# Loading scale rows ahead of shift rows for the last two K groups of a float32 encoder layer's first pass

**Profile.** How to read it: one execution, slowest core, us unless ns; L and a number is a source line. 1 busy time by engine, 2 the same in 40 slices (tenths; PEclk the granted TensorE clock), 3 DMA queues, 4 the chain that set the end, 5 groups by cost and what they waited for, 6 DMA issues and landing times.

```text
span 1354.9 us, 19994 instructions
## 1 busy us (share of the span) xinstructions
PE 1281.4 (95%) x7300; PEld 1107.6 (82%) x7300; DVE 966.4 (71%) x1253; ACT 577.9 (43%) x835; POOL 120.9 (9%) x208
## 2 busy tenths in 40 slices
PE   1989999999998999989999999999999999999996
PEld 1877988898887777878888888888888888888885
DVE  5767589988988886577798888665666566645556
ACT  1000544454434535446454545554555553333342
POOL 5332111201100100000000010000000000000000
PEclk9899999999999999999999999999999999999999
DMA  9999978866755756636788886555555557655552
GB/s 352 385 385 388 318 259 272 301 210 232 276 194 182 251 178 255 218 123 194 241 276 268 284 297 206 187 185 187 187 184 190 183 185 266 236 195 192 196 191 106
DMA packets 143197, 318.95 MB, mean 235 GB/s; under 512 B 12222, under 2 KB 19744, under 8 KB 142240
## 3 DMA queue, kind: packets, MB, share of 16 engines
q1 hardware_dynamic: 114672, 213.23, 46.8%
q0 software_dynamic: 28464, 104.89, 21.7%
HBM read 315.98 MB, written 2.10 MB: 235 GB/s over the span
## 4 chain that ended last, share of the span: by engine, by line
PE 75%; DVE 12%; DMA 8%; issue 2%; ACT 2%; POOL 0%; SPq 0%; DVEq 0%; POOLq 0%; ACTq 0%
PE M L1561 42%; PE G L1561 32%; DMA MODA<-in_w_mod_dram 6%; DVE ACC L948 4%; DVE WLO L929 2%; DMA RAW<-in_w_in_dram 1%; DMA MODR<-in_w_mod_dram 1%; ACT WHI L571 1%; PE M L1863 0%; PE M L1753 0%; DVE SM L1241 0%; DVE WLO L925 0%; DVE X L1338 0%; POOL MODR L505 0%; PE M L1998 0%
## 5 line engine op out<-in xcount | busy, mean ns | idle before, releaser
L929 DVE TENSOR_TENSOR WLO<-RAW,WHI 128x1024 fp32r<-128x1024 f32 x180 | 219.0, 1222 | 152.3 <-ACT WHI L571 151.7
L1561 PE MATMUL G<-HH,WHI 128*128 128x512 f32 (+2 forms) x1376 | 308.4, 345 | 0.4 <-ACT WHI L571 0.4
L933 DVE TENSOR_TENSOR WLO<-RAW,WHI 128x1024 fp32r<-128x1024 f32 x174 | 212.0, 1222 | 112.1 <-ACT WHI L577 112.1
L571 ACT ACTIVATE WHI<-RAW 128x1024 fp32r<-128x1024 f32 x180 | 189.6, 1058 | 193.5 <-PE M L1561 125.8
L577 ACT ACTIVATE WHI<-RAW 128x1024 fp32r<-128x1024 f32 x174 | 183.3, 1057 | 164.6 <-PE G L1561 94.0
L1561 PEld LDWEIGHTS G<-HH,WHI 128*128 128x128 f32 (+1 forms) x1376 | 230.5, 189 | 27.1 <-issue 3.7
L1561 PE MATMUL G<-HH,WLO 128*128 128x256 f32 (+1 forms) x1040 | 193.3, 283 | 0.0
L1561 PE MATMUL M<-HH,WHI 128*128 128x512 f32 x704 | 176.3, 392 | 0.0
L1561 PEld LDWEIGHTS G<-HH,WLO 128*128 128x128 f32 (+1 forms) x1040 | 159.4, 190 | 6.9
L948 DVE SCALAR_TENSOR_TENSOR ACC<-MODR,SM,ACC 128x1024 f32<-128x1024 f32 x118 | 150.7, 1277 | 12.6 <-DMA MODR<-in_w_mod_dram 10.5
L1561 PE MATMUL G<-WHI,HH 128*128 128x512 f32 x448 | 150.0, 400 | 0.0
(11 more groups left out here) (306 smaller groups left out, 1404.6 us busy)
## 6 DMA issues: line engine op xcount, KB each, us to landing
RAW<-in_w_up_dram SPq DMA_DIRECT2D x176, 512.0 KB, 4.2
MODR<-in_w_mod_dram POOLq DMA_DIRECT2D x160, 512.0 KB, 6.0
RAW<-in_w_in_dram SPq DMA_DIRECT2D x88, 512.0 KB, 6.6
RAW<-in_w_down_dram SPq DMA_DIRECT2D x88, 512.0 KB, 4.4
MODA<-in_w_mod_dram POOLq DMA_DIRECT2D x32, 512.0 KB, 13.5
RAW<-in_w_out_dram SPq DMA_DIRECT2D x32, 512.0 KB, 4.6
X<-in_x_dram SPq DMA_DIRECT2D x2, 1024.0 KB, 8.3
XR<-in_x_dram POOLq DMA_DIRECT2D x2, 1024.0 KB, 6.2
```

The source lines that it names most:

```text
L571: act.activation(split_weights(n)[0], RAW[:, s, :, :], ACT.Copy).then_inc(hi_done, 1)
L929: dve.tensor_tensor(low, RAW[:, s, :, :], high.bitcast(f32), ALU.subtract).then_inc(lo_done, 1)
L933: dve.tensor_tensor(WLO[:, s, :, :], RAW[:, s, :, :], WHI[:, s, :, :].bitcast(f32), ALU.subtract).then_inc(lo_done, 1)
L1561: return pe.matmul(out_, l, r, start=start, stop=stop, skip_group_check=True)
```

**Old kernel.**

| | before |
|---|---|
| median of 3 runs | 1361.64 us (1359.17 to 1362.4) |
| profiled execution, its own time | 1356.59 us |
| its span | 1354.9 us |
| TensorE busy | 1281.4 us (95%) |
| VectorE busy | 966.4 us (71%) |
| ScalarE busy | 577.9 us (43%) |
| memory read | 315.98 MB, 235 GB/s over the span |
| traffic in the first four of 40 slices (135.5 us) | 352, 385, 385, 388 GB/s |

**Task.**

```python
c_act = jax.nn.silu(c)
mod = c_act @ w_mod[l] + b_mod[l]                      # (1, 6 * 2048)
sh1, sc1, gt1, sh2, sc2, gt2 = jnp.split(mod, 6, axis=-1)
h = x * (1.0 + sc1) + sh1
proj = h @ w_in[l]                                     # 2048 rows (K) of weights
p_a, p_b, p_c, p_d = _split(proj, (A_COLS, B_COLS, C_COLS, D_COLS))
...
# group A (RWKV-7), on p_a:
p = p + (_shift_right(p) - p) * mu                     # mix with the token before
r, k, v, wl, al, gl = _split(p, A_SPLITS)
```

**Patch.** For K groups 2 and 3 (`SHIFT_LATE` = 2) the 16 loads of a part are regrouped: the first eight hold the scale columns of two row sets each, the last eight the shift columns. After the first eight, TensorE sums the scale columns (`late_part(m, 1)`), and VectorE multiplies the four x tiles by them (`scaled`). After the last eight, TensorE sums the shift columns and VectorE adds them to the tiles (`shifted`).

The order of the chunks in all groups becomes value, value, key, key, receptance, receptance, low-rank. In groups 2 and 3 the value chunks are multiplied by the scaled tiles without shift. Their weights go to a buffer of their own, `VRAW`; VectorE adds up weight rows times shift in `VACC` (`value_shift`), TensorE sums that over the partitions, and the sum enters as a bias when the value block is taken out of PSUM; the first token gets a correction. The setup steps of the RWKV stage move by one or two chunks accordingly.

```diff
...
     g, i = divmod(n, GROUP_CHUNKS)
     if g < GROUPS:
-        b = [K_BLOCK, K_BLOCK, LORA, R_BLOCK, R_BLOCK, V_BLOCK, V_BLOCK][i]
-        return (b, 4 * g, 4) if b == LORA else (b, 4 * g + 2 * (i in (1, 4, 6)), 2)
+        b = [V_BLOCK, V_BLOCK, K_BLOCK, K_BLOCK, R_BLOCK, R_BLOCK, LORA][i]
+        return (b, 4 * g, 4) if b == LORA else (b, 4 * g + 2 * (i % 2), 2)
     if n < 4 * CH_IN:
         return QI_BLOCK, 4 * (n - GROUPS * GROUP_CHUNKS), 4
     b, j = divmod(n, CH_IN)
     return b, 2 * j, 2
-DONE_IN = {23: K_BLOCK, 24: LORA, 26: R_BLOCK, 28: V_BLOCK, 32: QI_BLOCK} | \
+DONE_IN = {25: K_BLOCK, 26: V_BLOCK, 27: R_BLOCK, 28: LORA, 32: QI_BLOCK} | \
           {CH_IN * (b + 1): b for b in range(4, N_IN_BLOCKS)}
 DONE_AT = {b: n for n, b in DONE_IN.items()}
-MIXED = {K_BLOCK: 0, LORA: 4, R_BLOCK: 6, V_BLOCK: 10}
+MIXED = {K_BLOCK: 0, V_BLOCK: 4, R_BLOCK: 8, LORA: 12}
+SHIFT_LATE = 2
 EARLY = [10, 14]
...
-SETUP = {(23, 1): "squares", (24, 1): "norms", (26, 0): "lora gates", (25, 0): "inverse", (25, 1): "widen", (26, 1): "spread",
+SETUP = {(24, 1): "value shift", (25, 1): "squares", (26, 1): "norms", (27, 0): "inverse", (27, 1): "widen",
+         (28, 0): "lora gates", (28, 1): "spread",
          (29, 1): "lora", (30, 1): "cumulate", (31, 1): "hats", (32, 0): "masks"}
 RW_FROM = 33
 RW_TO = RW_FROM + UNITS * len(RW) // 2
...
     FHI = sb("FHI", [P, FT, T], 80, f32r)
     FLO = sb("FLO", [P, FT, T], 80 + FT, f32r)
+    VRAW, VACC = sb("VRAW", [P, 2 * (GROUPS - SHIFT_LATE), 2, 512], 32), sb("VACC", [P, GW], 176)
     MODR, MODA = sb("MODR", [P, RING, MOD_W], 80), sb("MODA", [P, FIRST_RING - RING, MOD_W], 156)
     ACC = sb("ACC", [P, 2, MOD_W], 96)
     PA = sb("PA", [P, 14, T], 104)
...
                 s, lap = q % RING, 4 * KT // FIRST_RING + (q - 4 * KT) // RING
             return s, (MODR[:, s, :] if s < RING else MODA[:, s - RING, :]), 16 * (lap + 1)
+        def first_raw(n):
+
+            g, i = divmod(n, GROUP_CHUNKS)
+            if SHIFT_LATE <= g < GROUPS and i < 2:
+                return VRAW[:, 2 * (g - SHIFT_LATE) + i, :, :]
+            return RAW[:, n % RING, :, :]
+
         def pair(b):
             if b == V_BLOCK:
                 return M[0], M[1]
...
                 if n >= RING:
                     sp.wait_ge(w_used if n - RING < WHOLE else lo_done, n - RING + 1)
                 if n == FIRST_CHUNKS:
-                    sp.wait_ge(mod_done, 4 * KT - 4)
+                    sp.wait_ge(mod_done, 3 * KT + 5)
+                if n == FIRST_CHUNKS + 3:
+                    sp.wait_ge(mod_done, 4 * KT - 5)
                 if n == WHOLE - 1:
                     sp.dma_start(W2A2[0:64, :], rwkv_w2[0]).then_inc(w2_in, 16)
                     sp.dma_start(W2A2[64:128, :], rwkv_a2[0]).then_inc(w2_in, 16)
...
                 if q >= FIRST_RING:
                     pool.wait_ge(mod_done, q - FIRST_RING + 1)
                 s, buf, _ = mod_slot(q)
-                pool.dma_start(buf.rearrange("p (s n) -> p s n", s=2),
-                               wm6[:, t, 0:2, m * 512:(m + 1) * 512]).then_inc(mod_in[s], 16)
+                if m < SHIFT_LATE:
+                    src = wm6[:, t, 0:2, m * 512:(m + 1) * 512]
+                else:
+                    src = wm6[:, 2 * (t % 8):2 * (t % 8) + 2, 1 - t // 8, m * 512:(m + 1) * 512]
+                pool.dma_start(buf.rearrange("p (s n) -> p s n", s=2), src).then_inc(mod_in[s], 16)
             def parts(first, last, turn):
                 with pool.Fori(first, last) as m:
...
                 if kt and kt % 4 == 0:
                     for n in range((kt // 4 - 1) * GROUP_CHUNKS, kt // 4 * GROUP_CHUNKS):
                         split_hi(n + AHEAD)
-                act.wait_ge(h_new, kt + 1)
+                if kt < 4 * SHIFT_LATE:
+                    act.wait_ge(h_new, kt + 1)
+                else:
+                    act.wait_ge(h_sh, kt + 1 - 4 * SHIFT_LATE)
                 act.activation(HHI[:, kt, :], XT[:, kt, :], ACT.Copy).then_inc(h_hi, 1)
             def evac_in(b):
...
                 act.wait_ge(w_used, DONE_AT[b])
                 banks = pair(b)
                 if b in A_TILES:
+                    if b == V_BLOCK:
+                        act.wait_ge(v_col, 1)
                     for i in range(2 * len(banks)):
                         j = A_TILES[b] + i
-                        act.activation(PA[:, j, :], banks[i // 2][:, (i % 2) * T:(i % 2) * T + T],
-                                       ACT.Copy, scale=OMU[:, j:j + 1]).then_inc(mixed, 1)
+                        src = banks[i // 2][:, (i % 2) * T:(i % 2) * T + T]
+                        if b == V_BLOCK:
+                            ins = act.activation(PA[:, j, :], src, ACT.Identity, scale=OMU[:, j:j + 1], bias=VSH[:, i:i + 1])
+                        else:
+                            ins = act.activation(PA[:, j, :], src, ACT.Copy, scale=OMU[:, j:j + 1])
+                        ins.then_inc(mixed, 1)
                     return
                 e = evac[b % 2]
                 if b == QI_BLOCK:
...
                 dve.tensor_tensor(WLO[:, s, :, :], RAW[:, s, :, :], WHI[:, s, :, :].bitcast(f32),
                                   ALU.subtract).then_inc(lo_done, 1)
+            def late_add(m, t, w):
+
+                shift, j = divmod(t, 8)
+                a = ACC[:, m % 2, shift * 512:(shift + 1) * 512]
+                for k in range(2):
+                    src, ck = w[:, k * 512:(k + 1) * 512], CC[:, 2 * j + k:2 * j + k + 1]
+                    if j == 0 and k == 0:
+                        dve.wait_ge(mod_sum, m - 1)
+                        mark(dve.tensor_scalar(a, src, ck, None, ALU.mult))
+                        settle()
+                        continue
+                    if k == 0:
+                        dve.wait_ge(mod_done, m * KT + t)
+                    ins = dve.scalar_tensor_tensor(a, src, ck, a, ALU.mult, ALU.add)
+                    if k == 0:
+                        mark(ins)
+                        settle()
+                ins.then_inc(mod_done, 1)
+
             def mod_add(m, t):
                 q = m * KT + t
                 s, w, landed = mod_slot(q)
                 dve.wait_ge(mod_in[s], landed)
+                if SHIFT_LATE <= m < GROUPS:
+                    late_add(m, t, w)
+                    return
                 a, ck = ACC[:, m % 2, :], CC[:, t:t + 1]
                 if t == 0:
                     if m >= 2:
...
                 dve.tensor_scalar(XT[:, kt, :], XT[:, kt, :], MC[:, SC1 + kt:SC1 + kt + 1],
                                   MC[:, SH1 + kt:SH1 + kt + 1], ALU.mult, ALU.add).then_inc(h_new, 1)
-            for g in range(GROUPS):
+            for g in range(SHIFT_LATE):
                 mod_add(g + 1, 0)
                 mod_cols(g)
                 dve.wait_ge(mod_col, g + 1)
...
                 mod_add(g + 1, 1)
                 for kt in range(4 * g, 4 * g + 4):
                     h_split(kt, 0)
-                if g == 0:
-                    for n in range(AHEAD):
-                        split_lo(n)
+                for t in range(MODS_BESIDE_H, KT if g < SHIFT_LATE - 1 else 8):
+                    mod_add(g + 1, t)
+
+            def scaled(g):
+                dve.wait_ge(sc_sum, g - SHIFT_LATE + 1)
+                at = slice(SC1 + 4 * g, SC1 + 4 * g + 4)
+                dve.tensor_tensor(MC[:, at], M[3][:, 4:8], BMC[:, at], ALU.add).then_inc(sc_col, 1)
+                dve.wait_ge(sc_col, g - SHIFT_LATE + 1)
+                for kt in range(4 * g, 4 * g + 4):
+                    dve.tensor_scalar(XT[:, kt, :], XT[:, kt, :], MC[:, SC1 + kt:SC1 + kt + 1], None, ALU.mult).then_inc(h_new, 1)
+
+            def shifted(g):
+                dve.wait_ge(mod_sum, g + 1)
+                at = slice(SH1 + 4 * g, SH1 + 4 * g + 4)
+                dve.tensor_tensor(MC[:, at], M[3][:, 0:4], BMC[:, at], ALU.add).then_inc(mod_col, 1)
+                dve.wait_ge(mod_col, g + 1)
+                dve.wait_ge(w_used, g * GROUP_CHUNKS + 2)
+                for kt in range(4 * g, 4 * g + 4):
+                    dve.tensor_scalar(XT[:, kt, :], XT[:, kt, :], MC[:, SH1 + kt:SH1 + kt + 1], None, ALU.add).then_inc(h_sh, 1)
+
+            def value_shift(g):
+                for i in range(4):
+                    w = first_raw(g * GROUP_CHUNKS + i // 2)[:, i % 2, :]
+                    ck = MC[:, SH1 + 4 * g + i:SH1 + 4 * g + i + 1]
+                    settle()
+                    if g == SHIFT_LATE and i == 0:
+                        ins = dve.tensor_scalar(VACC[:, :], w, ck, None, ALU.mult)
+                    else:
+                        ins = dve.scalar_tensor_tensor(VACC[:, :], w, ck, VACC[:, :], ALU.mult, ALU.add)
+                    if g == GROUPS - 1 and i == 3:
+                        ins.then_inc(v_acc, 1)
+                    else:
+                        mark(ins)
+
+            for g in range(SHIFT_LATE, GROUPS):
+                mod_add(g, 8)
+                scaled(g)
```

(75 more changed lines are left out.)

**Outcome.** Slower: a run takes 1.5% more time than it did.

| | before | after |
|---|---|---|
| median | 1361.64 us (5 runs, 1354.73 to 1364.61) | 1382.28 us (5 runs, 1375.01 to 1384.63) |
| ratio to before | | 1.0150, 95% interval 1.0128 to 1.0172 |
| profiled execution (span) | 1356.59 (1354.9) | 1375.01 (1373.3) |

The kernel became 20.6 us slower. The profiled executions differ by 18.4 us of span, and 16.0 us of that have come about when the split blocks start, at the end of the first pass. Single executions differ by several us (the profiled one after is the fastest of its five), so sizes are taken from medians and the order of events from the traces.

The account below looks back on a forecast made before the run. Loads at the bandwidth limit and TensorE's program order were to bind in turn. Split blocks at 164.5 against 161.98, plus spread matmul (1.95 us) and some stall, made 5 us later, mostly kept: 1366.5 us, range 1360.5 to 1371.5.

Parts of the forecast that it names:

- the late additions: VectorE, groups 2 and 3: adding seven loads after the scale half, 1.28 us each plus a second settle, about 9.7 us.
- the way from those keys to the split blocks: TensorE, end of group 3: keys near 144.5, five chunks 17.3 us, norm and value sums 2.5, split blocks at 164.5.
- What was forecast behind the start of the split blocks: End of the first pass: spread matmul, 1.95 us, and some stall; with the later split blocks, together 5 us later.
- The scale sum comes only behind group 1, and loads stand idle in the ring: Part 2: ninth load added at 82.82-84.10, TensorE in group 1 until about 97; VectorE waits, seven loads stand idle.
- Seven loads added afterwards, about 9.7 us; keys of group 2 near 112: Group 2: late additions of about 9.7 us against 7.1 us of value chunks; keys near 112, not 102.9.
- Group 2 ends near 130, keys of group 3 near 144.5: Five chunks end group 2 near 130, against 128.8; group 3: scale sum 131, adds to 142.4, keys near 144.5.
- From the keys of group 3 to the split blocks 17.3 us of chunks and 2.5 of sums: TensorE, end of group 3: five chunks, then norm and value sums; split blocks at 164.5, against 161.98.
- the stall: Behind the split blocks' start: some stall, since the receptance bank must be emptied with only one chunk between.
- The spread matmul comes behind the split blocks: End of the first pass: this matmul, 1.95 us, done before the split blocks until now, comes behind them.
- Most of it stays to the end: Rest of the kernel: TensorE is 95% busy afterwards, so most of the 5 us stays.
- Five chunks instead of seven behind the last load, 1356.5 us: Rival, last group: if group 2 ends sooner and loads set the shift, 1356.5 us; chance of faster 0.13.

**Why the prediction was right in direction and wrong in size.**

The prediction said 1366.5 us, 1360.5 to 1371.5, most likely slower. It was 1382.28: slower, but by 20.6 us, where about 5 had been forecast.

The main cause is the one that the prediction named: VectorE takes its list in order, and the scale columns of a late group stand in it ahead of the group's seven shift loads, while TensorE makes the sum for them only behind the chunks of the group before. VectorE waited 14.20 us in group 2, then made 14 half-width additions in 11.3 us against 7.1 us of value chunks, and TensorE waited 4.59 us for them; group 3 repeated the additions and the 4.59 us. Two removals show it. With TensorE's scale sum of group 2 two chunks earlier the kernel took 1368.98 us (1.0044 to 1.0082 of before); with half of the additions left out and the order kept it took 1368.69 (1.0040 to 1.0101); with both, 1364.15 (1.0009 to 1.0041). Each alone gives back about 13.5 us of the 20.6 and both together 18.1, so the two overlap: part of the loss needs both the wait and work behind it that is longer than what covers it. The traces agree: the split blocks start at 177.95 us after the change, and at 170.1, 168.0 and 164.0 in these three runs, against 162.0 before.

What failed is the size of two terms. The split blocks were to start at 164.5 us (the terms themselves add up to 164.3) and started at 177.95, 13.5 us later. First, the late additions were priced as if full-width, at 9.7 us for seven loads, and took 11.3 in each group; with the low clock behind the wait this brought the keys of group 3 5.9 us later than forecast. Second, the way from those keys to the split blocks was priced at 19.8 us, with every chunk at full clock and no wait among them, and took 27.6, so 7.8 us more. What was forecast behind the start of the split blocks, about 2.5 us, came out (2.4 in the spans). The 20.6 us of the medians are 2.2 more than the spans of the two traces differ, and no trace places these.

Point by point:

- *The scale sum comes only behind group 1, and loads stand idle in the ring.* Right: VectorE idle from 85.2 to 99.4 us, the load queue up to 16.3 us.
- *Seven loads added afterwards, about 9.7 us; keys of group 2 near 112.* Too small: 11.3 us, keys at 115.0. The forecast took 1.28 us a load and a little more, as for one addition of 1024 columns. But a load is now two additions of 512 columns; each takes 752 ns and starts 0.81 us after the one before, so a load takes 1.6 us. The Trainium skill, "VectorE: DVE Perf Modes", section on the TRN2 errata, says that VectorE operations that read SBUF pay a fixed extra latency per instruction; the trace agrees, since twice 752 ns is 17% more than 1283.
- *Group 2 ends near 130, keys of group 3 near 144.5.* Too early by 4.0 and 5.9 us: the group ended at 134.0 and the keys started at 150.4. Of the 5.9 us, 3.0 come from the later keys of group 2, 1.0 from its five chunks, the first of which ran at the low clock, and most of the rest from the additions of group 3, 11.4 us again instead of 9.7.
- *From the keys of group 3 to the split blocks 17.3 us of chunks and 2.5 of sums.* This is where the sum failed most: 27.6 us. The sums took 2.6, but the five chunks took 22.1: behind the wait the two key chunks took 9.70 us instead of 7.15, and the low-rank chunk 5.39 instead of 3.7. Another 2.9 us were waits, 2.52 of them of the norm sums for ScalarE. The kernel before had already shown the price of a chunk behind a wait: its two key chunks of group 3 took 8.83 us, where the two chunks ahead of that wait took 7.07. With the norm sums' wait alone removed the kernel still took 1382.26 us, for the split blocks then waited 5.10 us until the PSUM banks of the receptance block, which they reuse, were emptied: that is the stall for which the prediction had about 0.5 us. ScalarE begins that emptying only behind the split of chunk 28, for whose load it waited 4.64 us there; no run tells the load from the emptying.
- *The spread matmul comes behind the split blocks.* Right in place, small in price: with the new order of chunks and set-up steps alone the kernel took 1363.16 us, 1.0015 of before (0.9998 to 1.0032).
- *Most of it stays to the end.* Right: 16.0 us at the start of the split blocks, 18.4 us of span.
- *Five chunks instead of seven behind the last load, 1356.5 us.* It did not come, even with the sum of group 2 moved up and half of VectorE's additions left out. In that run the keys of group 3 start at 139.84, 7.2 us later than the 132.66 of before, and the two value chunks ahead of them are worth 7.1: the head start is only moved. There the shift tiles waited for the first load of the next part, which landed at 138.2 us, against 130.9 before. It was issued 8.8 us later (132.98 against 124.22), when VectorE had freed its place in the ring, and VectorE had waited 7.85 us in order for the scale sum of group 3 ahead of that. So the trace points to the same wait again; no run removed it there. The 2.65 us that remain in that run over the kernel before are not told apart from the price of the new order, since the intervals overlap (1.0009 to 1.0041, and 0.9998 to 1.0032); in its trace the split blocks start 2.0 us later than before and waited 2.24 us for the receptance banks.

Expectations of the study failed too. Scaling only after all 16 additions of a part was to bring 8 to 11 us and brought 4.6 (1377.71 us, ratio 1.0117, 1.0093 to 1.0141), since the value chunks of group 3 then waited 11.20 us for VectorE. The early scale sum of group 2 was to bring 5 to 8 us and brought 13.3.

**What to carry to other kernels.**

When a small result of one engine is put into the in-order list of another, look at what stands behind it there: ask when the first engine's own list reaches it, and whether the work that piles up meanwhile fits into what covers it. Before a stage is split in two for an early start, ask whether the engine that feeds the second half is the one that waits for the first; here it was, and the early start did not come. Price narrowed operations from rows of that width, and work behind an idle stretch of TensorE from rows behind such a stretch.

**What the runs showed of the hardware.**

- A float32 multiply-add on VectorE with a scalar per partition took 752 ns for 512 columns and 1283 ns for 1024: 531 ns more for 512 more columns, so about 220 ns were fixed if the rest grows with the width.
- After the change TensorE's granted clock was 0.50 (1.2 GHz) from 112 to 118 us, behind an idle stretch of 4.59 us, and 1.00 from 118 to 124 us; in group 3 two chunks took 9.70 us behind such a stretch and 7.15 without one. In the kernel with half the additions, which has no wait of that length in group 2, the four key and receptance chunks of group 2 took 14.05 us, against 15.54 in the changed kernel.
